# The sample states times q, as products of high and low parts, later in the head's order

## The chip, the cores and the metric

The kernel runs on one core of one Trainium2 chip. The metric is the time of the device for one execution, in microseconds, as the median of several runs. The five engines of the core have queues of their own: TensorE (PE in the rows; its weight loads are listed as PEld), VectorE (DVE), ScalarE (ACT), GpSimd (POOL) and SyncE (SP). Each takes its instructions in program order and meets the others at semaphores.

## The reference

One layer of a decoder: two token mixers side by side (HGRN2 with 8 heads, and RG-LRU), gates that merge them, and a SwiGLU channel mixer, for a prompt of 512 tokens and 8 sample tokens that carry recurrent states. All arrays are float32. The change touches the HGRN2 heads of the sample tokens alone. For each head and each of the 8 samples:

```
S_new = f[:, None] * S0 + k[:, None] * v[None, :]     # 128 x 128 state, per sample and head
o     = q @ S_new                                     # 128 values
o     = o * rsqrt(mean(o * o) + 1e-6) * hg_onorm * silu(og)
```

`S_new` is an output too.

## The kernel before

All activations lie turned, 128 channels on the partitions by T = 520 columns, 512 of the prompt and 8 of the samples. The projections are the bulk of the work. They run with operands split into a high and a low part of type fp32r: ACT copies a block of raw weights to `wh` (`prep`, L320), DVE writes the difference to `wl` (L681), and PE multiplies high by high, high by low and low by high (`ktile`, L1178). A unit is one block of 128 output channels: 8 k-tiles of 6 products of 260 columns, into one of two pairs of banks, `proj(0)` and `proj(1)`. A unit waits until its bank is free (`proj_free`), and may carry other work as fills: `fill[i]` runs behind k-tile 2i + 1, so fill 3 runs behind the last product of the unit, after that product has told of the unit's end (`unit_done`).

A head takes four units (value, q, forget gate, output gate), and the head's own work is spread over them and over the units of the next head: in the turn of head h of the loop (L1355 to L1362, L379 to L417, L872 to L918) the engines end head p = h - 1 and begin head h. Seven turns have a head before them; the eighth head is ended by hand in the first units of the RG-LRU stage (ACT from L516, DVE from L979, PE from L1385).

What is ended of the samples of head p in a turn, and who does it:

- `outer` (PE, L1307), fills 0 and 1 of unit 4h + 2: the products k v of all samples; `sample_states` (DVE, L816): eight steps that make the new states `SS`, four behind each `outer`.
- `sample_out` (PE, L1313), fill 2 of the same unit: 8 products in plain float32, the state of a sample as the weights, its column of q as the one moving column, into 8 columns of the bank `PM`.
- `squares` (ACT, L445 and L446): the squares of the prompt's 512 and of the samples' 8 values, behind both results.
- `state_out` (ACT's queue, L428 and L431): two DMA issues, the prompt's and the samples' states.
- `head_sums` (PE, L1318 and L1319), fill 3: sums over the partitions by a matrix of ones.
- `roots` (ACT, L450 to L454): two logarithms, which tell `a_ln`, and an exponential. `gate_head` (DVE, L827) and what follows use them.

On ACT there stand between `state_out` and `roots` the copy that splits the next unit's weights (L320) and the Sigmoid of the forget gate (L410); behind `roots` stands the copy of the turned values (L414). In unit 4h + 3 PE turns the values in fill 0 (L1243), then runs `score(h, 0)` in fill 1 (L1264, 128 columns), which waits for `a_ln` of head p and for the gates of head h from DVE, then `score(h, 1)` in fill 2, which waits for the copy of the turned values, and `score(h, 2)` in fill 3.

In the eighth head the unit behind `head_sums` waits for `proj(1)`, which DVE frees in `gelu` (L953) behind ACT's Tanh (L483); `gate_sums` (L1381) waits for the roots of the eighth head and for DVE's convolution.

Of the kernel before, what the change touches and what calls it, by code (L numbers as in the profile page):

```python
# [5 lines left out]
F32 = mybir.dt.float32  # L6
F32R = mybir.dt.float32r
U8 = mybir.dt.uint8
ALU = mybir.AluOpType
AF = mybir.ActivationFunctionType  # L10
MUL, ADD, SUB = ALU.mult, ALU.add, ALU.subtract

P = 128
# [63 lines left out]
def hybrid_decoder(nc, x_prompt, x_sample, x_turned, state_hgrn, w_in, lru_w_a, lru_w_x, w_branch_a, w_branch_b, w_out,  # L77
                   w_ffn_in, w_ffn_out, params_in, hst_in, cst_in, ident_in, masks_in,
                   y_p, y_s, hg_p, hg_s, h_rows, c_rows):
    with ExitStack() as ctx:  # L80
        def sb(name, shape, dt=F32):
            return ctx.enter_context(nc.sbuf_tensor(name, shape, dt))
# [3 lines left out]
        def E(name):  # L86
            if name not in sems:
                sems[name] = ctx.enter_context(nc.semaphore(name))
            return sems[name]
# [15 lines left out]
        eps = sb("eps", [P, 1])  # L105
        rt = sb("rt", [P, 2 * NB])
        stk = sb("stk", [P, 2, 3 * NB], F32R)
        sel = sb("sel", [3 * NB, NB])
        cst = sb("cst", [P, NH, 3 * NB])
        hst = sb("hst", [P, NH, NB])  # L110
# [53 lines left out]
        NS = 3 * NB  # L164
        spare = acts[:, 60:64].rearrange("p a t -> p (a t)")
        VBD, STOK = spare[0:NS, 0:NB * P], spare[0:NS, NB * P:(NB + 2) * P]
        QS = extra[:, 1280:1280 + NB]
        TOFF = {}
        at = 0
        for b in (2, 4, 8, 16, 32, 64, 128):  # L170
# [139 lines left out]
        def _(eng):  # L310
# [68 lines left out]
            def hg_steps(h, prev):  # L379


                if prev:
                    prep(4 * h + 1, 1)
                    eng.wait_ge(E("unit_done"), 4 * h)
                    eng.wait_ge(E("d_f"), h)
                    act(halves(SIG), proj(1), AF.Sigmoid).then_inc(E("a_sg"), 1)

                prep(4 * h + 2, 2)
                if not prev:
                    exponentials()  # L390
                eng.wait_ge(E("unit_done"), 4 * h + 1)
                if prev:
                    sample_rows(h - 1)
                act(halves(VT), proj(0), AF.Copy).then_inc(posted(0), 1)
                if prev:
                    turned_keys(h - 1)

                prep(4 * h + 3, 3)
                eng.wait_ge(E("unit_done"), 4 * h + 2)
                if prev:  # L400
                    eng.wait_ge(posted(1), 2 * h)
                act(halves(SIG), proj(1), AF.Sigmoid).then_inc(E("a_sq"), 1)
                if prev:
                    squares(h - 1)
                    state_out(h - 1)

                prep(4 * h + 4, 0)
                eng.wait_ge(E("unit_done"), 4 * h + 3)
                eng.wait_ge(posted(1), 2 * h + 1)
                act(halves(SIG), proj(0), AF.Sigmoid).then_inc(posted(2), 1)  # L410
                if prev:
                    roots(h - 1)
                eng.wait_ge(E("p_vt"), h + 1)
                act(VTOK, SA, AF.Copy).then_inc(E("a_vt"), 1)  # L414
                if prev:
                    out_high(h - 1)
                    state_in(h)  # L417
# [23 lines left out]

            def squares(h):
                eng.wait_ge(E("p_os"), h + 1)
                eng.wait_ge(E("p_so"), h + 1)
                ch.link(act(SQ[:, 0:TP], PO, AF.Square))  # L445
                act(SQ[:, TP:T], PM[:, 0:NB], AF.Square).then_inc(E("a_square"), 1)  # L446

            def roots(h):
                eng.wait_ge(E("p_ones"), h + 1)
                ch.link(act(SQ[:, 0:TP], SB, AF.Ln, bias=eps[:, 0:1], scale=1.0 / P))  # L450
                act(SQ[:, TP:T], PM[:, NB:2 * NB], AF.Ln, bias=eps[:, 0:1], scale=1.0 / P).then_inc(E("a_ln"), 1)
                ch.wait()
                eng.wait_ge(E("a_ln"), h + 1)
                act(SQ, SQ, AF.Exp, scale=-0.5).then_inc(E("a_rs"), 1)  # L454
# [5 lines left out]
            hg_steps(0, False)  # L460
            eng.dma_start(SS, state_hgrn[0, :, 0].rearrange("b k v -> k b v")).then_inc(E("st_in"), 16)
            with eng.Fori(1, NH) as h:
                ch.begin(h - 1, 2)
                hg_steps(h, True)
                ch.end(NH - 1)

# [60 lines left out]
            eng.wait_ge(E("p_os"), NH)  # L527
            squares_of_ly(0)
            prep(u0 + 3, 3)
            squares(h)  # L530
            state_out(h)
            gelu_tanh(0)
# [138 lines left out]
        def _(eng):  # L671
# [139 lines left out]
            def sample_states(h):  # L811
                eng.wait_ge(E("st_in"), h * 16 + 16)
                for k, bank in enumerate((PM, SB)):
# [5 lines left out]
                            ch.link(o)  # L819
                    o.then_inc(E("d_half"), 1)  # L820

            def gate_head(h):

                eng.wait_ge(E("a_ln"), h + 1)
                eng.wait_ge(E("a_ohi"), h)
                eng.wait_ge(E("d_olo"), h)
                ch.link(stt(O1[:, 0:TP], PO, PRM(R_ON), SOG[:, 0:TP], MUL, MUL))  # L827
                stt(O1[:, TP:T], PM[:, 0:NB], PRM(R_ON), SOG[:, TP:T], MUL, MUL).then_inc(E("d_o1"), 1)

            def norm_head(h):  # L830
                ch.wait()
# [40 lines left out]
            def hg_steps(h, prev):  # L872

                if prev:
                    prep(4 * h + 1, 1)
                    level(h - 1, 4)
                    stack_samples(h - 1)
                    out_gate(h - 1)
                    level(h - 1, 5)
                    level(h - 1, 6)  # L880
                    level(h - 1, 7)

                prep(4 * h + 2, 2)
                if not prev:
                    lower_bound()
                if prev:
                    level(h - 1, 8)
                    sample_values(h - 1)
                    chunk_states(h - 1)

                prep(4 * h + 3, 3)
                if prev:
                    sample_states(h - 1)
                    eng.wait_ge(E("p_os"), h)
                eng.wait_ge(E("a_sq"), h + 1)
                tt(halves(QP), proj(1), halves(SIG), MUL).then_inc(posted(1), 1)

                if not prev:
                    softplus()
                prep(4 * h + 4, 0)  # L900
                eng.wait_ge(posted(0), 2 * h + 2)
                eng.wait_ge(posted(1), 2 * h + 1)
                if prev:
                    eng.wait_ge(E("p_so"), h)
                ch.link(cp(QS, QP[:, TP:T]))
                lbs = lambda a: lb[:, a:a + 1] if isinstance(a, int) else lb[:, bass.ds(a, 1)]
                ch.then_wait(ts(FF, SIG, lbs(h + NH), lbs(h), MUL, ADD))
                ts(KS, FF, -1.0, 1.0, MUL, ADD).then_inc(E("d_f"), 1)  # L908
                eng.wait_ge(E("d_f"), h + 1)
                if prev:  # L910
                    gate_head(h - 1)
                level(h, 1)
                if prev:
                    norm_head(h - 1)
                level(h, 2)
                if prev:
                    head_low(h - 1)
                level(h, 3)  # L918
# [71 lines left out]
            conv(0)  # L990
            prep(u0 + 3, 3)
            sample_states(h)
            gelu_inner(0)
            gelu(0)
            gate_head(h)
# [173 lines left out]
        def _(eng):  # L1169
# [138 lines left out]
                    .then_inc(E("p_outer"), 1)  # L1308

            def sample_out(h):  # L1310
                eng.wait_ge(E("d_half"), h * 2 + 2)
                for b in range(NB):
                    o = mm(PM[:, b:b + 1], SS[:, b, :], QS[:, b:b + 1], start=True, stop=True)  # L1313
                o.then_inc(E("p_so"), 1)

            def head_sums(h):
                eng.wait_ge(E("a_square"), h + 1)
                mm(SB, ones[:], SQ[:, 0:TP], start=True, stop=True)  # L1318
                mm(PM[:, NB:2 * NB], ones[:], SQ[:, TP:T], start=True, stop=True).then_inc(E("p_ones"), 1)  # L1319

            def half_unit(s, hf, after=None):
                eng.wait_ge(E("lo_ready"), s + 1)
# [28 lines left out]
            def hg_steps(h, prev):  # L1351
                p = h - 1
                if not prev:
                    first_units()
                else:  # L1355
                    unit(4 * h, 0, XN, {k: [lambda k=k: score(p, k + 3)] for k in range(4)}, free=2 * h)
                    unit(4 * h + 1, 1, XN, {0: [lambda: score(p, 7), lambda: turn_sample(p)], 1: [lambda: turn_keys(p)],
                                            2: [lambda: key_values(p)], 3: [lambda: out_scores(p)]}, free=2 * h)
                unit(4 * h + 2, 2, XN, {0: [lambda: out_states(p), lambda: outer(p, 0)], 1: [lambda: outer(p, 1)],
                                        2: [lambda: sample_out(p)], 3: [lambda: head_sums(p)]} if prev else None, free=2 * h + 1)  # L1360
                unit(4 * h + 3, 3, XN, {0: [lambda: turn_values(h, prev)], 1: [lambda: score(h, 0, prev)],
                                        2: [lambda: score(h, 1)], 3: [lambda: score(h, 2)]}, free=2 * h + 1)  # L1362

            hg_steps(0, False)
# [3 lines left out]
            def gate_sums(n):  # L1368
# [10 lines left out]
                for a, bank in enumerate((pr, pi)):  # L1379
                    for hf in range(2):  # L1380
# [6 lines left out]
            unit(u0 + 1, 1, XN, {0: [lambda: score(h, 7), lambda: turn_sample(h)], 1: [lambda: turn_keys(h)],  # L1387
                                 2: [lambda: key_values(h)], 3: [lambda: out_scores(h)]}, free=v)
            unit(u0 + 2, 2, XN, {0: [lambda: out_states(h), lambda: outer(h, 0)], 1: [lambda: outer(h, 1)],
                                 2: [lambda: sample_out(h)], 3: [lambda: head_sums(h)]}, free=v + 1)  # L1390
            unit(u0 + 3, 3, XN, {2: [lambda: gate_sums(0)]}, free=v + 1)
            with eng.Fori(1, Q_LRU) as i:
                u0, v = i * 4 + 4 * G_LRU, i * 2 + 2 * G_LRU
                unit(u0, 0, XN, {1: [lambda: gate_sums((i - 1, 1))]}, free=v)
# [143 lines left out]
```

## Time and profile before

| | us |
|---|---|
| median of 3 runs (1084.15 to 1084.93) | 1084.79 |
| the profiled execution, its own time | 1083.09 |
| its span, from the first to the last instruction | 1081.3 |
| PE busy in it | 1049.4 |
| DVE busy in it | 570.6 |
| ACT busy in it | 430.4 |
| mean granted clock of PE, as a share | 0.993 |

Busy time counts an engine while an instruction of it runs; issuing a DMA, waiting and branching don't count. Times in rows are from the span's start. In a timeline, records of one line that follow each other are merged into one row: the start of the first, the time to the end of the last, and their number; records of PE overlap, so the start of the next row tells more of the pace than the length. Brackets give the idle time of the engine before the row and what ended it. The granted clock is the share that the chip allowed PE in a stretch, 1.00 or 0.50 at one moment.

### The profile page before, as it was taken

What the parts mean: (1) busy time and instruction counts of PE and PEld (TensorE: products, weight loads), DVE (VectorE), ACT (ScalarE), POOL (GpSimd) and SP (SyncE); (2) the same over time, 40 slices, a digit from 0 to 9 for tenths busy, and PEclk for the clock granted to TensorE, in tenths of its full rate; (3) what the DMA queues carried; (4) which work ended last, traced back from release to release, by engine and by line L of the source; (5) the groups of instructions that cost most, each with busy time, mean ns of one, the idle gap of its engine ahead of it and who ended that gap; (6) DMA issues with size and microseconds to landing.
All of it is one profiled execution on the core that took longest, in us unless ns stands there. A gap on an engine that the chain in (4) does not pass through costs nothing.

```text
span 1081.3 us, 21621 instructions
## 1 busy us (share of the span) xinstructions
PE 1049.4 (97%) x8530; PEld 1031.0 (95%) x8530; DVE 570.6 (53%) x1026; ACT 430.4 (40%) x586; POOL 1.4 (0%) x6
## 2 busy tenths in 40 slices
PE   6999999999999999999999997899999999999997
PEld 6999999999998899999999997799999999999997
DVE  5756655765665988633333333755545445422223
ACT  6443542444344888522222234732232332322222
POOL 0000000000000000000000000000000000000000
PEclk9999999999999999999999999999999999999999
DMA  7322232232222332333323343033233233133322
GB/s 216 98 81 78 80 99 73 85 99 80 80 88 67 89 87 83 94 87 97 94 82 95 97 158 98 20 98 90 85 97 96 78 97 92 55 92 96 95 78 79
DMA packets 182567, 98.23 MB, mean 91 GB/s; under 512 B 3784, under 2 KB 181192, under 8 KB 182408
## 3 DMA queue, kind: packets, MB, share of 16 engines
q1 hardware_dynamic: 164376, 88.62, 27.9%
q10 hardware_dynamic: 18080, 9.04, 2.8%
q8 instruction: 21, 0.34, 0.1%
q0 software_dynamic: 80, 0.15, 0.0%
q14 instruction: 10, 0.08, 0.0%
HBM read 90.79 MB, written 7.00 MB: 90 GB/s over the span
## 4 chain that ended last, share of the span: by engine, by line
PE 92%; DVE 3%; ACT 2%; DMA 1%; issue 1%; SPq 0%; DVEq 0%; ACTq 0%
PE proj L1178 79%; PE pr L1264 5%; DMA tmp<-in_x_prompt 1%; PE pi L1313 1%; PE pr L1318 1%; PE pr L1381 1%; PE pr L1287 1%; PE pi L1295 1%; PE pi L1381 1%; PE pi L1301 0%; ACT wh L320 0%; PE proj L1328 0%; DVE tmp L1077 0%; DVE acts L1065 0%; DVE raw L1157 0%
## 5 line engine op out<-in xcount | busy, mean ns | idle before, releaser
L1178 PE MATMUL proj<-acts,wh 128*128 128x260 f32 x4864 | 796.9, 286 | 11.1 <-DVE acts L1065 9.3
L1178 PEld LDWEIGHTS proj<-acts,wh 128*128 128x128 f32 x4864 | 668.7, 189 | 18.0 <-DVE acts L1065 10.9
L1178 PE MATMUL proj<-acts,wl 128*128 128x260 f32 x2432 | 490.7, 283 | 0.0
L1178 PEld LDWEIGHTS proj<-acts,wl 128*128 128x128 f32 x2432 | 375.5, 189 | 0.0
L681 DVE TENSOR_TENSOR wl<-raw,wh 128x1024 fp32r<-128x1024 f32 (+2 forms) x164 | 190.9, 1164 | 273.4 <-ACT wh L320 273.3
L320 ACT ACTIVATE wh<-raw 128x1024 fp32r<-128x1024 f32 (+2 forms) x164 | 165.8, 1011 | 355.7 <-PE proj L1178 352.5
L1264 PE MATMUL pr<-tmp 128*128 128x64 f32 (+1 forms) x512 | 65.8, 271 | 0.1
L1264 PEld LDWEIGHTS pr<-tmp 128*128 128x128 f32 x512 | 62.5, 191 | 0.9 <-DVE tmp L908 0.3
L766 DVE TENSOR_TENSOR tmp<-tmp 128x256 f32<-128x256 f32 x56 | 23.7, 423 | 24.4 <-PE pr L1264 24.3
L637 ACT ACTIVATE acts<-tmp 128x520 f32 (+1 forms) x21 | 13.5, 641 | 42.4 <-DVE tmp L1125 42.4
L634 ACT ACTIVATE tmp<-tmp 128x520 f32<-128x520 f32 x21 | 13.5, 641 | 40.0 <-DVE tmp L1116 40.0
L778 DVE COPY_PREDICATED tmp<-masks,pr 128x256 f32<-128x256 uint8 x56 | 29.0, 518 | 0.0
L445 ACT ACTIVATE tmp<-pi 128x512 f32<-128x512 f32 x8 | 4.8, 599 | 56.2 <-PE pi L1313 56.2
L1128 DVE TENSOR_TENSOR acts<-tmp,acts 128x520 f32 (+1 forms) x21 | 14.7, 700 | 23.0 <-ACT acts L637 23.0
L690 DVE TENSOR_TENSOR extra<-extra 128x520 f32<-128x520 f32 x14 | 9.8, 698 | 27.1 <-ACT extra L598 21.0
L768 DVE TENSOR_TENSOR tmp<-tmp 128x256 f32<-128x256 f32 x56 | 23.5, 420 | 0.0
L1118 DVE TENSOR_TENSOR tmp<-tmp 128x520 f32<-128x520 f32 x21 | 14.7, 700 | 14.9 <-ACT tmp L634 14.9
L932 DVE SCALAR_TENSOR_TENSOR tmp<-tmp,prm 128x552 f32<-128x552 f32 x24 | 19.1, 794 | 4.3 <-ACT tmp L512 3.6
L1044 DVE TENSOR_TENSOR tmp<-proj,tmp 128x520 f32<-128x520 f32 x8 | 5.6, 701 | 27.5 <-PE proj L1178 27.5
L1037 DVE TENSOR_TENSOR tmp<-proj,tmp 128x520 f32<-128x520 f32 x8 | 5.6, 700 | 24.3 <-PE proj L1178 24.1
L1313 PEld LDWEIGHTS pi<-extra,tmp 128*128 128x128 f32 x128 | 15.0, 191 | 1.0 <-DVE tmp L816 1.0
L598 ACT ACTIVATE extra<-proj 128x520 f32<-128x520 f32 x8 | 4.8, 606 | 27.4 <-PE proj L1178 27.4
(220 smaller groups left out, 747.3 us busy)
## 6 DMA issues: line engine op xcount, KB each, us to landing
raw<-in_w_in SPq DMA_DIRECT2D x64, 512.0 KB, 4.0
raw<-in_w_ffn_in SPq DMA_DIRECT2D x44, 512.0 KB, 3.7
raw<-in_w_ffn_out SPq DMA_DIRECT2D x16, 384.0 KB, 3.4
raw<-in_w_ffn_out SPq DMA_DIRECT2D x16, 320.0 KB, 3.2
tmp<-in_state_hgrn ACTq DMA_DIRECT2D x8, 512.0 KB, 4.1
out<-tmp ACTq DMA_DIRECT2D x8, 512.0 KB, 3.2
raw<-in_w_branch_a SPq DMA_DIRECT2D x8, 512.0 KB, 3.7
raw<-in_w_branch_b SPq DMA_DIRECT2D x8, 512.0 KB, 3.7
```

What stands on the lines that cost most here:

```text
L320: act(wh[:, s % 2, 0:nk], raw[:, s, 0:nk], AF.Copy).then_inc(E("hi_ready"), 1)
L681: tt(wl[:, s % 2, 0:nk], raw[:, s, 0:nk], wh[:, s % 2, 0:nk].bitcast(F32), SUB).then_inc(E("lo_ready"), 1)
L766: ch.link(tt(q2, q2, tb[:, :, 0:1].to_broadcast([P, n, b]), MUL))
L768: tt(k1, k1, tb[:, :, 1:2].to_broadcast([P, n, b]), MUL).then_inc(E("d_L"), 1)
L778: eng.copy_predicated(cols_of(AT, hs)[:, :, 1, :], mask(i).rearrange(v, b=hs), bank[:, 0:TP // 2].rearrange(v, b=hs)).then_inc(E("d_take"), 1)
L932: ch.link(stt(XF, XP[:, j:j + NX - (CW - 1)], w(j), XF, MUL, ADD))
L1118: ch.then_wait(tt(U(2), U(0), U(1), MUL))
L1128: tt(lo_of(HD, j), U(3), hi_of(HD, j).bitcast(F32), SUB).then_inc(E("d_hlo"), 1)
L1178: o = mm(pp[par][:, hf, 0:TH], w, x[:, hf * TH:(hf + 1) * TH], start=start and n == 0, stop=stop and n == 2)
L1264: o = mm(bank[:, k * n:(k + 1) * n], KS[:, k * P:(k + 1) * P], rhs, start=True, stop=True)
L1313: o = mm(PM[:, b:b + 1], SS[:, b, :], QS[:, b:b + 1], start=True, stop=True)
L1381: o = mm(bank[:, hf, 0:TH], wblock(2 * bb + a), XC[:, hf * TH:(hf + 1) * TH], start=True, stop=True)
```

## The change

The new states are split: ACT copies them to `SSH` (fp32r) in two halves, each behind its half of `sample_states`, and ahead of the Sigmoid of q; DVE writes the rest to `SSL`. q of the samples is split likewise into the two columns of `qs`. `sample_out` then is 16 products in fp32r: for each sample `SSH` and `SSL` as the weights, both columns moving, added up in a pair of columns of `PM`; DVE adds the pair (`sample_sum`) to `SO`, which the small Square and the gate read.

The order changes too. `sample_out` moves from fill 2 of unit 4h + 2 to fill 3, behind `head_sums`; the sums of the samples become a step of their own (`sample_sums`), in fill 0 of unit 4h + 3. The large Square no longer waits for `sample_out`; the small Square waits for `sample_sum`, and stands where it stood, ahead of `state_out`. The eighth head is changed in the same way.

```diff
+        qs = sb("qs", [P, NB, 2], F32R)
...
-        QS = extra[:, 1280:1280 + NB]
+        SSH, SSL = (acts[:, a:a + 2].rearrange("p a t -> p (a t)")[:, 0:NB * P].rearrange("p (b v) -> p b v", b=NB)
+                    for a in (48, 50))
+        QHI, QLO = qs[:, :, 0], qs[:, :, 1]
+        SO = extra[:, 1280:1280 + NB]
+        SPAIR = PM[:, 0:2 * NB].rearrange("p (b n) -> p b n", n=2)
+        SSUM = PM[:, 2 * NB:3 * NB]
...
                 prep(4 * h + 3, 3)
+                if prev:
+                    states_high(h - 1)
                 eng.wait_ge(E("unit_done"), 4 * h + 2)
                 if prev:
                     eng.wait_ge(posted(1), 2 * h)
...
             def squares(h):
                 eng.wait_ge(E("p_os"), h + 1)
-                eng.wait_ge(E("p_so"), h + 1)
-                ch.link(act(SQ[:, 0:TP], PO, AF.Square))
-                act(SQ[:, TP:T], PM[:, 0:NB], AF.Square).then_inc(E("a_square"), 1)
+                act(SQ[:, 0:TP], PO, AF.Square).then_inc(E("a_square"), 1)
+                eng.wait_ge(E("d_so"), h + 1)
+                act(SQ[:, TP:T], SO, AF.Square).then_inc(E("a_ssq"), 1)
+
+            def states_high(h):
+                for k in range(2):
+                    eng.wait_ge(E("d_half"), 2 * h + 1 + k)
+                    act(SSH[:, 4 * k:4 * k + 4], SS[:, 4 * k:4 * k + 4], AF.Copy).then_inc(E("a_sh"), 1)
...
                 eng.wait_ge(E("p_ones"), h + 1)
                 ch.link(act(SQ[:, 0:TP], SB, AF.Ln, bias=eps[:, 0:1], scale=1.0 / P))
-                act(SQ[:, TP:T], PM[:, NB:2 * NB], AF.Ln, bias=eps[:, 0:1], scale=1.0 / P).then_inc(E("a_ln"), 1)
+                act(SQ[:, TP:T], SSUM, AF.Ln, bias=eps[:, 0:1], scale=1.0 / P).then_inc(E("a_ln"), 1)
...
             prep(u0 + 3, 3)
+            states_high(h)
             squares(h)
             state_out(h)
             gelu_tanh(0)
...
+            def states_low(h):
+                for k in range(2):
+                    b = slice(4 * k, 4 * k + 4)
+                    eng.wait_ge(E("a_sh"), 2 * h + 1 + k)
+                    tt(SSL[:, b], SS[:, b], SSH[:, b].bitcast(F32), SUB).then_inc(E("d_sl"), 1)
+
+            def sample_sum(h):
+                eng.wait_ge(E("p_so"), h + 1)
+                eng.tensor_reduce(SO, SPAIR, mybir.AxisListType.X, ADD).then_inc(E("d_so"), 1)
...
-                stt(O1[:, TP:T], PM[:, 0:NB], PRM(R_ON), SOG[:, TP:T], MUL, MUL).then_inc(E("d_o1"), 1)
+                stt(O1[:, TP:T], SO, PRM(R_ON), SOG[:, TP:T], MUL, MUL).then_inc(E("d_o1"), 1)
...
                 if prev:
                     sample_states(h - 1)
+                    states_low(h - 1)
                     eng.wait_ge(E("p_os"), h)
                 eng.wait_ge(E("a_sq"), h + 1)
                 tt(halves(QP), proj(1), halves(SIG), MUL).then_inc(posted(1), 1)
...
+                if prev:
+                    sample_sum(h - 1)
                 prep(4 * h + 4, 0)
                 eng.wait_ge(posted(0), 2 * h + 2)
                 eng.wait_ge(posted(1), 2 * h + 1)
-                if prev:
-                    eng.wait_ge(E("p_so"), h)
-                ch.link(cp(QS, QP[:, TP:T]))
+                ch.link(cp(QHI, QP[:, TP:T]))
                 lbs = lambda a: lb[:, a:a + 1] if isinstance(a, int) else lb[:, bass.ds(a, 1)]
                 ch.then_wait(ts(FF, SIG, lbs(h + NH), lbs(h), MUL, ADD))
+                tt(QLO, QP[:, TP:T], QHI.bitcast(F32), SUB)
                 ts(KS, FF, -1.0, 1.0, MUL, ADD).then_inc(E("d_f"), 1)
...
             sample_states(h)
+            states_low(h)
+            sample_sum(h)
             gelu_inner(0)
             gelu(0)
...
             def sample_out(h):
-                eng.wait_ge(E("d_half"), h * 2 + 2)
+                eng.wait_ge(E("d_sl"), h * 2 + 2)
                 for b in range(NB):
-                    o = mm(PM[:, b:b + 1], SS[:, b, :], QS[:, b:b + 1], start=True, stop=True)
+                    for n, w in enumerate((SSH, SSL)):
+                        o = mm(SPAIR[:, b, :], w[:, b, :], qs[:, b, :], start=n == 0, stop=n == 1)
                 o.then_inc(E("p_so"), 1)
 
             def head_sums(h):
                 eng.wait_ge(E("a_square"), h + 1)
                 mm(SB, ones[:], SQ[:, 0:TP], start=True, stop=True)
-                mm(PM[:, NB:2 * NB], ones[:], SQ[:, TP:T], start=True, stop=True).then_inc(E("p_ones"), 1)
+
+            def sample_sums(h):
+                eng.wait_ge(E("a_ssq"), h + 1)
+                mm(SSUM, ones[:], SQ[:, TP:T], start=True, stop=True).then_inc(E("p_ones"), 1)
...
                 unit(4 * h + 2, 2, XN, {0: [lambda: out_states(p), lambda: outer(p, 0)], 1: [lambda: outer(p, 1)],
-                                        2: [lambda: sample_out(p)], 3: [lambda: head_sums(p)]} if prev else None, free=2 * h + 1)
-                unit(4 * h + 3, 3, XN, {0: [lambda: turn_values(h, prev)], 1: [lambda: score(h, 0, prev)],
+                                        3: [lambda: head_sums(p), lambda: sample_out(p)]} if prev else None, free=2 * h + 1)
+                unit(4 * h + 3, 3, XN, {0: ([lambda: sample_sums(p)] if prev else []) + [lambda: turn_values(h, prev)], 1: [lambda: score(h, 0, prev)],
                                         2: [lambda: score(h, 1)], 3: [lambda: score(h, 2)]}, free=2 * h + 1)
...
             unit(u0 + 2, 2, XN, {0: [lambda: out_states(h), lambda: outer(h, 0)], 1: [lambda: outer(h, 1)],
-                                 2: [lambda: sample_out(h)], 3: [lambda: head_sums(h)]}, free=v + 1)
-            unit(u0 + 3, 3, XN, {2: [lambda: gate_sums(0)]}, free=v + 1)
+                                 3: [lambda: head_sums(h), lambda: sample_out(h)]}, free=v + 1)
+            unit(u0 + 3, 3, XN, {0: [lambda: sample_sums(h)], 2: [lambda: gate_sums(0)]}, free=v + 1)
```

## Rows read from the trace of the kernel before

**Rows 1.** Head of the page: span, and busy time of each engine.
```profile
span 1081.3 us, 21621 instructions
PE 1049.4 (97%) x8530; PEld 1031.0 (95%) x8530; DVE 570.6 (53%) x1026; ACT 430.4 (40%) x586; POOL 1.4 (0%) x6
```

**Rows 2.** Groups of PE by form, the whole span: busy, mean ns | idle before, releaser.
```profile
L1313 PE MATMUL pi<-extra,tmp 128*128 128x1 f32 x128 | 14.8, 245 | 0.8 <-DVE tmp L816 0.8
```

**Rows 3.** Timeline of PE, one turn: start us, length us, instructions.
```profile
108.67 1.84 PE L1313 MATMUL pi<-extra,tmp 128*128 128x1 f32 x16
110.37 0.72 PE L1178 MATMUL proj<-acts,wh 128*128 128x260 f32 x4
...
111.17 0.64 PE L1178 MATMUL proj<-acts,wh 128*128 128x260 f32 x4
...
111.89 1.02 PE L1318 MATMUL pr<-tmp,ones 128*128 128x512 f32 x2
112.75 0.28 PE L1319 MATMUL pi<-tmp,ones 128*128 128x8 f32 x2
112.89 0.71 PE L1178 MATMUL proj<-acts,wh 128*128 128x260 f32 x4
...
116.27 1.05 PE L1264 MATMUL pr<-tmp 128*128 128x128 f32 x8
...
118.60 1.00 PE L1264 MATMUL pr<-tmp 128*128 128x64 f32 x8
```

**Rows 4.** Timeline of weight loads (PEld), two narrow stretches of the same turn.
```profile
110.34 0.19 PEld L1178 LDWEIGHTS proj<-acts,wh 128*128 128x128 f32 x1
...
110.45 0.19 PEld L1178 LDWEIGHTS proj<-acts,wh 128*128 128x128 f32 x1
```

**Rows 5.** Timeline of ACT, the same turn; in brackets the idle time before, and its releaser.
```profile
110.61 0.60 ACT L445 ACTIVATE tmp<-pi 128x512 f32<-128x512 f32 x1 [7.25 <-PE pi L1313]
...
111.33 0.38 ACTq L431 DMA_DIRECT2D out<-tmp  x1
112.15 1.06 ACT L320 ACTIVATE wh<-raw 128x1024 fp32r<-128x1024 f32 x1 [0.88 <-PE proj L1178]
...
115.61 0.26 ACT L451 ACTIVATE tmp<-pi,eps 128x8 f32<-128x8 f32 x1
...
117.78 0.58 ACT L414 ACTIVATE tmp<-pr 128x512 f32<-128x512 f32 x1
```

**Rows 6.** Timeline of DVE, the same turn.
```profile
107.22 1.12 DVE L816 SCALAR_TENSOR_TENSOR tmp<-tmp,pr 128x128 f32<-128x128 f32 x4 [0.93 <-PE pr L1307]
...
113.24 1.23 DVE L681 TENSOR_TENSOR wl<-raw,wh 128x1024 fp32r<-128x1024 f32 x1 [4.29 <-ACT wh L320]
...
117.36 0.69 DVE L756 TENSOR_TENSOR tmp<-tmp 128x512 f32<-128x512 f32 x1 [0.53 <-PE pr L1264]
```

**Rows 7.** Timeline of PE, ACT and DVE around the eighth head's sample states.
```profile
337.20 1.95 PE L1313 MATMUL pi<-extra,tmp 128*128 128x1 f32 x16 [0.84 <-DVE tmp L816]
...
343.10 0.73 PE L1178 MATMUL proj<-acts,wh 128*128 128x260 f32 x4
...
355.80 1.68 PE L1381 MATMUL pr<-tmp 128*128 128x260 f32 x4 [2.00 <-DVE tmp L936]
...
340.20 0.64 ACT L483 ACTIVATE tmp<-tmp 128x520 f32<-128x520 f32 x1 [0.30 <-issue]
...
343.28 0.69 ACT L450 ACTIVATE tmp<-pr,eps 128x512 f32<-128x512 f32 x1 [1.14 <-PE pi L1319]
...
340.87 0.70 DVE L953 SCALAR_TENSOR_TENSOR tmp<-tmp,proj 128x520 f32<-128x520 f32 x1 [3.12 <-ACT tmp L483]
```

**Rows 8.** Stretches: us, then PE, PEld, DVE, ACT, POOL busy, granted clock, DMA share, GB/s.
```profile
339.20:342.60 3.40, 3.40 (x14) 2.88 (x14) 0.70 (x1) 2.58 (x4) 0.00 (x0) 0.50 0.54 173
355.80:359.40 3.60, 3.60 (x10) 2.90 (x11) 3.53 (x9) 2.56 (x4) 0.00 (x0) 0.56 0.00 0
698.00:702.00 4.00, 2.76 (x23) 2.55 (x22) 2.13 (x3) 3.96 (x6) 0.00 (x0) 1.00 0.43 128
```

More of the change, by code:

```diff
@@ L462, in _ @@
             with eng.Fori(1, NH) as h:
-                ch.begin(h - 1, 2)
+                ch.begin(h - 1, 1)
                 hg_steps(h, True)
```

## The prediction

> **What bounds the kernel now.** Read the head of the page first: TensorE (PE) is busy for 97% of a span of 1081.3 us, so whatever lengthens PE's own queue, or makes it wait, is paid in full, and work on other engines costs something only where PE waits for it [rows 1]. Next come the groups of instructions, for the product that is changed: 128 records over eight heads, 16 a head, and PE idle ahead of them for 0.8 us in all [rows 2]. So the wait that the old order has at this product is small. The rest is read from the timeline of one turn of the head loop, which the other turns repeat: PE's rows around the changed products [rows 3], the weight loads where the old product ends [rows 4], then ScalarE (ACT) and VectorE (DVE) in the same 15 us [rows 5, 6], and last the eighth head, which is written out after the loop [rows 7], with the clock granted to PE after a wait [rows 8]. The reader is to see two things in them. PE has no gap in this turn. And ACT is nearly as tight: from the load-splitting copy at 112.15 to the copy of the turned values at 117.78 it hardly rests, and the logarithms that PE waits for at 116.27 end at 115.87 [rows 3, 5].
>
> **The product itself.** Before: 8 products in plain fp32 of one column, each of two records, so 16. After: 16 products in fp32r of two columns, one record each if they go as the projections do. Before, the block runs from 108.67 to the next projection at 110.37, 1.70 us, its last record ending at 1.84 [rows 3]. With one column there is nothing to stream, so the price is the weight load. Two fp32r loads that follow the block begin 0.11 us apart, 110.34 and 110.45, about as the 16 of the block do (1.70 / 16), so I price an fp32r load as an fp32 load: 16 x 0.11 = 1.8 us, no gain [rows 4]. Bounds: 0.12 each, if the pace of a 260-column product holds (12 of them in 1.52 us, the first one late), 1.9 us; from below, half a load, 0.9 us, by nothing that a row shows.
> The Trainium skill ("TensorE: Matmul & The Clock Gate", sections on LDWEIGHTS and on the weight-path modes) makes a load cost its 128 columns over 1.2 GHz, an estimated 107 ns, in agreement with the 0.11 us here, but says that a fast load comes on for 128 weights of a type other than FP32, about 2x measured, while for fp32 it lists no win; whether fp32r counts as FP32 it does not say. By it the block would be 0.9 us in place of 1.8.
> One switch between kinds goes: the four projections behind the block at 110.37 take 0.72 us, four in the middle of a stretch 0.64 [rows 3]. One fill less gives back some 0.08 us a head; I take -0.7 us for eight heads.
>
> **The other added work.** DVE gets two differences of 128x512 (0.69 us each by the row of that size) and a sum and a difference of 8 columns (nearest row: ACT's logarithm of 8 columns, 0.26 [rows 5]; I take 0.2, bounds 0.1 and 0.3); it has just finished the states at 108.34 and idles until 113.24, so the large ones lie beside other work [rows 6]. ACT gets two copies of 128x512, 0.6 us each [rows 5], in an idle stretch that ended only at 110.61. If that cover were gone they would cost 2.6 us a head.
>
> **What is moved, and what stands behind it.** The move costs, not the work. The small Square of ACT now waits for DVE's sum, which waits for the product, which now comes after the unit's last projection. ACT takes its instructions in order, so behind that Square stand two DMA issues (the states out), the copy that splits the next weights, the Sigmoid of the forget gate, both logarithms and the copy of the turned values; PE needs the logarithms for `score(h, 0)` and the copy for `score(h, 1)`. Times for the turn of rows 3:
> - PE skips the block at 108.67 and has done the last projection at 108.67 + 1.52 = 110.2. ACT: states done at 107.22 + 1.12 = 108.34; copy, Sigmoid and large Square behind it, 0.6 each, end near 110.2. PE may wait here for 0 to 0.3 us; I take 0.1.
> - `head_sums` 0.86 (111.89 to 112.75), then 1.8 for the product: unit 4h+3 starts at 113.0, where it started at 112.89. For PE this is a draw.
> - The product lands 0.14 after that (1.84 against 1.70), near 113.1; the sum takes 0.2 and each hand-over 0.1 (110.51 to 110.61 is one): small Square at 113.45.
> - From the start of the Square that heads this group to the end of the second DMA issue went 110.61 to 111.71, 1.10 us [rows 5]. These hid under a wait for PE until 112.15. Now nothing hides them: the copy starts at about 114.6, 2.45 late. That issues hold ACT is seen in the eighth head, where the Tanh at 340.20 has 0.30 us of idle put down to "issue" [rows 7].
> - Behind it ACT has no slack to speak of, so the logarithms end at 115.87 + 2.45 = 118.3 and the turned values at 118.36 + 2.45 = 120.8. PE wanted them at 116.27 and 118.60: slack 0.40 and 0.24. After a hand-over of 0.1, `score(h, 1)` is 2.3 us late, nearly all of it spent idle ahead of `score(h, 0)`. DVE's path to the same product starts from the same copy and is taken to follow with it.
> - Seven turns have a previous head: 7 x 2.3 = 16.1 us. Bounds for one: 1.3 if the two issues took no time of ACT, 2.9 if the head's sums wait 0.3, the sum takes 0.3 and the loads 0.12.
>
> **The eighth head.** PE's 0.84 us wait at 337.20 goes from its place, but `head_sums` now waits for copy, copy and Square, until about 338.5; plus 0.86 and 1.8 is 341.2, landing at 341.4. The sum stands ahead of DVE's two gelu steps, and the small Square and the issues ahead of ACT's Tanh: sum 341.7, Tanh at 342.8 to 343.4, second gelu step (0.70) at 344.1; it frees the bank that the next unit needs. So that unit starts at 344.2, not 343.10 [rows 7]. The sample's sum over ones comes 1.5 us into that unit (at most 2.6 at the low clock, an estimate from the 1.6 us that a fall costs in all, below), so the logarithm that began at 343.28 begins at 346.0 to 347.1. The ACT chain behind it ends at the gate products at 355.80, for which PE waits 2.00 us already; it shifts by the same 2.7 to 3.8. I take 3.3; bounds 1 (if only the bank counts) and 5.
>
> **The clock.** In 339.2:342.6 the granted clock was 0.50, the lower of its two levels, after a wait of 0.84 and the thin block; in 355.8:359.4 it was 0.56 on the mean after a wait of 2.00; in 698:702, with 1.24 us idle (2.76 busy of 4.00), it stayed 1.00 [rows 7, 8]. The same stretch from the block to unit 4h+3 took 5.90 us in the eighth head (337.20 to 343.10) and 4.22 in the turn of rows 3, so a fall costs some 1.6 us. The new wait of 2.0 to 2.2 us is like the one that was followed by a fall; I take 4 falls in 7 turns, 6 us, bounds 0 and 11.
> The Trainium skill (same page, section on a second failure mode of the clock gate) tells of a kernel that pays for the clock again and again through small idles of PE between groups of products; the fall behind the wait of 2.00 us agrees with it, the wait of 1.24 us without one does not.
>
> **Sum.** 16.1 + 3.3 + 6 - 0.7 = 24.7 us. The profiled execution took 1083.09, 1.79 more than its span; the median of the runs is 1084.79, 1.70 above it. So 1107.8 beside the profile, 1109.5 beside the median.
>
> **Rivals.**
> - *The hold-up is shorter:* the issues slip in beside the wait, 1.3 a turn, few falls: 9.1 + 2 + 1.6 - 0.7 = 12, so 1097. Against it: the Tanh's 0.30 us of "issue". Chance 0.13.
> - *The loads get cheap:* 0.9 a head off the block, from PE's time and from ACT's chain alike: 24.7 - 7.2 = 17.5, so 1102. Against it: rows 4. Chance 0.08.
> - *The hold-up never reaches PE, and the kernel is not slower:* then only the gains count, the 0.84 wait and its slow stretch of 1.6 in the eighth head, and 0.7: 3.1 us, so 1081.7. Its place is ACT's copy at 112.15; it decides from the point where that copy starts less than 0.3 us late. For it: only a few instructions of 8 columns are new on the chain. Against it: the product itself, 1.8 us behind the unit's end, and 1.10 of issues. Chance 0.08, of which 0.03 comes out within the measurement.
> - *The change doesn't give one record for a product:* with two passes each, 32 loads, 1.8 a head more on PE and on ACT's chain: 24.7 + 14.4, so 1124. Against it: the projections of the same type have one. Chance 0.05.
> - *The clock falls in every turn, or the turns wait longer:* 24.7 + 5 + 4, so 1118. Chance 0.1.
>
> **How the numbers follow.** The forecast has 0.56, with its own range of 1102 to 1116. The range takes in the shorter hold-up and the cheap loads below, and most of the falls above: 1096 to 1118. A difference under 0.2% is not told from none here. Slower is everything but the third rival: 0.92, same 0.03, faster 0.05.
>
> **What would show it.** Right: the copy of the next weights on ACT starts some 1.2 us after the small Square; seven gaps of about 2 us on PE ahead of the 128x128 scores, ended by ACT's logarithm; 128 records for the product; stretches at 0.50 in some turns; the unit after the eighth head's product waits for the gelu step. Wrong: no gap ahead of the scores (then ACT had slack that I don't see), a block much shorter than 1.7 us, or gaps of 1 us.

## The result

The changed kernel takes 1101.82 us in the median of 5 runs (1101.01 to 1103.19); the kernel before took 1084.79 beside it. The ratio is 1.0171, 95% interval 1.0157 to 1.0184: slower by 18.5 us (17.0 to 20.0). The forecast was 24.7 slower, from the mechanism that the trace shows; what was too large is above all the term for falls of PE's clock, none of which came in the turns. One execution of experiment 1 below, at 1470.59 us with a mean granted clock of 0.65, is left out of its ratio.

**The waits of PE**, after the change, longest first (line waited at <- who ended it: us in total, times, longest):

```profile
PE pr L1292 <- ACT tmp L464: 11.8, 7, 1.7
PE proj L1206 <- DVE acts L1093: 9.0, 5, 7.1
PE proj L1257 <- DVE extra L712: 5.9, 1, 5.9
PE proj L1206 <- DVE tmp L979: 3.8, 2, 2.7
...
PE pr L1413 <- DVE tmp L962: 1.9, 2, 1.7
...
PE pr L1347 <- ACT tmp L452: 0.6, 1, 0.6
```

The first line is new: seven waits of `score(h, 0)` (L1292) for the second logarithm (L464). So is the fourth: 2.67 is the unit behind the product in the eighth head, which waits for the second gelu step, and 1.18 comes later in that head's end. The wait ahead of the product [rows 2] is gone. The second and third lines belong to other stages and are about as before.

**PE in one turn** of the loop (start us, length us; 128x2 is the changed product):

```profile
112.82 0.65 PE L1206 MATMUL proj<-acts,wh 128*128 128x260 f32 x4
...
114.25 1.06 PE L1347 MATMUL pr<-tmp,ones 128*128 128x512 f32 x2
114.75 2.24 PE L1342 MATMUL pi<-qs,acts 128*128 128x2 f32 x16
116.86 0.73 PE L1206 MATMUL proj<-acts,wh 128*128 128x260 f32 x4
...
118.38 0.28 PE L1351 MATMUL pi<-tmp,ones 128*128 128x8 f32 x2
118.52 0.63 PE L1271 MATMUL pr<-ident,tmp 128*128 128x128 f32 x4
...
120.18 0.40 PE L1206 MATMUL proj<-acts,wl 128*128 128x260 f32 x2
122.26 1.13 PE L1292 MATMUL pr<-tmp 128*128 128x128 f32 x8 [1.68 <-ACT tmp L464]
...
124.76 1.08 PE L1292 MATMUL pr<-tmp 128*128 128x64 f32 x8
```

**Weight loads of the product** in that turn:

```profile
114.73 0.19 PEld L1342 LDWEIGHTS pi<-qs,acts 128*128 128x128 f32 x1 [0.24 <-issue]
115.16 1.75 PEld L1342 LDWEIGHTS pi<-qs,acts 128*128 128x128 f32 x15 [0.24 <-issue]
```

**ACT in the same turn:**

```profile
113.55 0.59 ACT L452 ACTIVATE tmp<-pi 128x512 f32<-128x512 f32 x1
117.24 0.21 ACT L454 ACTIVATE tmp<-extra 128x8 f32<-128x8 f32 x1 [3.10 <-DVE extra L844]
117.38 0.36 ACTq L436 DMA_DIRECT2D out<-tmp  x1
117.84 0.39 ACTq L439 DMA_DIRECT2D out<-tmp  x1
118.41 1.06 ACT L326 ACTIVATE wh<-raw 128x1024 fp32r<-128x1024 f32 x1 [0.96 <-issue]
...
121.86 0.26 ACT L464 ACTIVATE tmp<-pi,eps 128x8 f32<-128x8 f32 x1
```

**DVE in the same turn:**

```profile
117.03 0.17 DVE L844 TENSOR_REDUCE extra<-pi 128x8 f32<-128x16 f32 x1 [2.54 <-PE pi L1342]
119.50 1.23 DVE L695 TENSOR_TENSOR wl<-raw,wh 128x1024 fp32r<-128x1024 f32 x1 [2.29 <-ACT wh L326]
...
121.38 0.42 DVE L934 TENSOR_SCALAR tmp<-tmp 128x520 f32<-128x520 f32 x1
```

Read PE, ACT and DVE against each other. The large Square (L452) ends at 114.14; ACT then stands for 3.10 us until DVE's sum of the pairs releases the small Square (L454) at 117.24. The copy of the next weights (L326), which could have begun when the unit's last projection ended near 114.4, begins at 118.41, 1.17 behind the small Square, 0.96 of it put down to the issues. The logarithms end at 122.12, and PE, done with its k-tiles at 120.58, goes on at 122.26. DVE's gates (L934), which `score(h, 0)` needs as well, end at 121.80, only 0.32 sooner, and they too come from behind the late copy: DVE's split of the weights (L695) waits 2.29 us for it. Before, the logarithms were done 0.40 us before PE came [rows 3, 5].

**The clock** behind this wait, and the wait of 2.67 us in the eighth head with the clock behind it (rows with a colon are stretches, with the columns of rows 8):

```profile
122.30:126.00 3.70, 3.70 (x31) 3.60 (x32) 2.83 (x6) 2.81 (x4) 0.00 (x0) 1.00 0.46 132
...
360.42 1.21 PE L1206 MATMUL proj<-acts,wh 128*128 128x260 f32 x4 [2.67 <-DVE tmp L979]
...
360.20:363.70 3.50, 3.28 (x15) 3.31 (x16) 0.07 (x1) 0.72 (x2) 0.00 (x0) 0.51 0.29 90
```

Behind the waits of the other six turns the granted clock is 1.00 as well.

**By stages**, from the starts of `score(0, 0)`, `score(7, 0)` and the later gate products of the eighth head's end (the fourth group of L1381, L1413 after) in both timelines:

| stretch | before | after | difference |
|---|---|---|---|
| start of the span to `score(0, 0)` | 40.35 | 42.38 | 2.03 |
| to `score(7, 0)`, seven turns | 265.53 | 279.87 | 14.34 |
| eighth head, to the fourth group of gate products | 78.25 | 81.68 | 3.43 |
| the rest | 697.18 | 697.49 | 0.31 |
| span | 1081.3 | 1101.4 | 20.1 |

The first line is not of the change: among all the kernels here, whose code in that stretch differs by one DVE difference of 8 columns at most, it lay between 39.85 and 43.35. It was over 42 in the four traces in which the granted clock was 0.50 from 24.0 to 25.7 us (the changed kernel and experiments 1, 3 and 4), and at most 41.44 in the other six. Without it 18.1 us are left, beside 18.5 of the ratio.

### The profile page after: what moved, and what is told of

It reads as the page before. It is cut to its first block, busy times and chain, and to the rows that moved or that the text cites. A ratio compares the mean times of both kernels' runs of the same rounds, so it can differ in the third digit from the quotient of the medians.

```text
span 1101.4 us, 21661 instructions
## 1 busy us (share of the span) xinstructions
PE 1051.0 (95%) x8530; PEld 1030.9 (94%) x8530; DVE 583.1 (53%) x1058; ACT 440.7 (40%) x602; POOL 1.4 (0%) x6
## 4 chain that ended last, share of the span: by engine, by line
PE 87%; ACT 4%; DVE 3%; issue 2%; DMA 1%; ACTq 1%; SPq 0%; DVEq 0%
PE proj L1206 75%; PE pr L1292 5%; DMA tmp<-in_x_prompt 1%; PE pi L1342 1%; ACT L463 1%; PE pr L1347 1%; PE pr L1315 1%; PE pi L1323 1%; ACT wh L326 1%; ACT tmp L463 0%; PE pi L1329 0%; PE proj L1360 0%; PE pr L1413 0%; PE pi L1413 0%; ACT tmp L418 0%
## 5 line engine op out<-in xcount | busy, mean ns | idle before, releaser
L695 DVE TENSOR_TENSOR wl<-raw,wh 128x1024 fp32r<-128x1024 f32 (+2 forms) x164 | 190.9, 1164 | 260.1 <-ACT wh L326 259.9
L326 ACT ACTIVATE wh<-raw 128x1024 fp32r<-128x1024 f32 (+2 forms) x164 | 165.8, 1011 | 356.9 <-PE proj L1206 346.7
L1292 PE MATMUL pr<-tmp 128*128 128x64 f32 (+1 forms) x512 | 67.0, 273 | 12.0 <-ACT tmp L464 11.8
L1292 PEld LDWEIGHTS pr<-tmp 128*128 128x128 f32 x512 | 62.3, 191 | 14.9 <-DVE tmp L934 13.5
L459 ACT ACTIVATE acts<-tmp 128x512 fp32r<-128x512 f32 x16 | 10.1, 633 | 36.9 <-DVE tmp L830 36.9
L1342 PEld LDWEIGHTS pi<-qs,acts 128*128 128x128 f32 x128 | 15.5, 192 | 3.8 <-issue 3.8
L1342 PE MATMUL pi<-qs,acts 128*128 128x2 f32 x128 | 17.9, 270 | 0.0
```

The costliest lines, as they stand in the source:

```text
L326: act(wh[:, s % 2, 0:nk], raw[:, s, 0:nk], AF.Copy).then_inc(E("hi_ready"), 1)
L695: tt(wl[:, s % 2, 0:nk], raw[:, s, 0:nk], wh[:, s % 2, 0:nk].bitcast(F32), SUB).then_inc(E("lo_ready"), 1)
L1292: o = mm(bank[:, k * n:(k + 1) * n], KS[:, k * P:(k + 1) * P], rhs, start=True, stop=True)
L1342: o = mm(SPAIR[:, b, :], w[:, b, :], qs[:, b, :], start=n == 0, stop=n == 1)
```

## The experiments

H stands for the theory of the prediction (the late product holds ACT's queue), P for the rival that the products in parts and the splitting cost the time, Q for the rival that DVE is what is held. Times are medians; the kernel before took 1084.31 beside the first four and 1084.58 beside the last four.

**1. The small Square behind the Sigmoid, in the loop alone.** On ACT, in the turn (comments in the cuts of code are added here):

```diff
                 if prev:
-                    squares(h - 1)          # large, wait, small
+                    squares(h - 1)          # large alone
                     state_out(h - 1)
                 prep(4 * h + 4, 0)
...
                 if prev:
+                    sample_squares(h - 1)   # wait, small
                     roots(h - 1)
```

> The changed kernel, but in the seven turns of the loop the small Square of ACT stands behind the Sigmoid of the forget gate, and the two issues of the states behind the large Square; products, sums and their place on PE stay as changed, and so does the eighth head. Theory H (the late product holds ACT's queue): the seven gaps of 1.7 us on PE ahead of score(h, 0) go, 7 x 2.08 = 14.6 us, about 1087. Rival P (the products in parts and the splitting are what costs): stays at 1102. Rival Q (it is DVE that is held, by the sum that stands ahead of its split of the weights): the gaps stay, ended by DVE, at most a third of the 14.6 comes back.

Measured 1087.2 us; the ratio to the kernel before is 1.0032 (1.0019 to 1.0046), 14.6 less than the changed kernel. Seven turns take 265.59 us, before 265.53. ACT in a turn:

```profile
110.73 0.36 ACTq L437 DMA_DIRECT2D out<-tmp  x1
110.99 0.59 ACT L410 ACTIVATE tmp<-proj 128x520 f32<-128x520 f32 x1
111.18 0.39 ACTq L440 DMA_DIRECT2D out<-tmp  x1
111.47 0.59 ACT L453 ACTIVATE tmp<-pi 128x512 f32<-128x512 f32 x1
112.44 1.06 ACT L326 ACTIVATE wh<-raw 128x1024 fp32r<-128x1024 f32 x1 [0.37 <-PE proj L1210]
113.40 0.59 ACT L418 ACTIVATE tmp<-proj 128x520 f32<-128x520 f32 x1
115.17 0.21 ACT L457 ACTIVATE tmp<-extra 128x8 f32<-128x8 f32 x1 [1.18 <-DVE extra L848]
```

The copy of the weights again waits for PE (0.37), not for the issues, and the small Square still waits 1.18 us for DVE, now with neither the copy nor the Sigmoid behind it; the logarithms end at 117.54, and PE comes to `score(h, 0)` at 118.36 without a wait. The product, its place on PE and DVE's queue are those of the changed kernel, and the loss is gone: H holds in the loop, P and Q fall there.

**2. The eighth head alone.** The small Square goes behind the Tanh, and DVE's sum behind the gelu steps:

```diff
             squares(h)                      # ACT; large alone
             state_out(h)
             gelu_tanh(0)
+            sample_squares(h)
             roots(h)
...
-            sample_sum(h)                   # DVE
             gelu_inner(0)
             gelu(0)
+            sample_sum(h)
```

> The changed kernel, but in the eighth head alone the small Square stands behind the Tanh and DVE's sum behind its two gelu steps. H: the unit behind the product no longer waits 2.67 us for the gelu step, the logarithm starts some 4 us sooner, the gate products follow; 3 to 4 us less than the changed kernel, about 1098, and the seven gaps of 1.7 us stay. P: no difference, 1102.

Measured 1097.09 us, ratio 1.012 (1.0103 to 1.0138), 4.7 less than the changed kernel. In the trace the stretch of the eighth head takes 79.00 in place of 81.68, 2.7 less, where 3 to 4 were expected; what the medians show beyond that lies within the spread of the start. The wait of 2.67 us is gone, the seven in the loop stay at 1.68 to 1.72.

**3. Both.**

> Both reorderings at once, in the loop and in the eighth head. H: 1102 - 14.6 - 3.5 = 1083.7, the kernel before to within 0.3%, since the 16 loads cost PE the same in either type; the one gain left is a switch between kinds of product less in each head, 0.7 us. P: above 1095.

Measured 1082.95 us (12 runs), ratio 0.9988 (0.9977 to 0.9999). By stages it is no faster than before: the seven turns take 265.57 us (before 265.53), the eighth head 78.72 (78.25), the rest 697.42 (697.18). The interval leaves 1 out by a hundredth of a per cent, but no stage shows a gain, and the start of the span alone spreads by 3 us; so I take it as the same. In the turns, all the work that the change adds, the 16 products in parts, both splits, and the sums, costs nothing that can be measured, once nothing waits behind it. The eighth head is a less clean comparison: its trace has one fall of the clock (0.50 in 343.90:347.20) where the kernel before has two [rows 8], and two waits that the kernel before does not have, 1.08 us for DVE's split of the weights and 1.17 for a gelu step. The expected 0.7 us from one switch between kinds less is not seen: a turn takes 37.93 against 37.92.

**4. The move alone**, with the old product. From the kernel before: 8 plain products of one column, no splits and no sum on DVE, but `sample_out` behind `head_sums`, and the small Square and its sum over ones set apart (`head_sums` also waits for the states, whose bank it overwrites):

```diff
-    2: [lambda: sample_out(p)], 3: [lambda: head_sums(p)]
+    3: [lambda: head_sums(p), lambda: sample_out(p)]        # unit 4h + 2
+    0: [lambda: sample_sums(p), lambda: turn_values(h)]     # unit 4h + 3
```

> The kernel before with the move alone: the product stays 8 plain fp32 products of one column, without splitting and without DVE's sum, but goes behind the sums of the head, and the small Square and the samples' sum over ones are set apart as in the changed kernel. H: the hold-up is there in full but for the sum of DVE (0.2 us a turn): 7 x 1.9 + 3.4 = 16.7, about 1101. P: 1085.

Measured 1101.34 us, ratio 1.0153 (1.0134 to 1.0173). Its waits of PE:

```profile
PE pr L1264 <- ACT tmp L451: 10.8, 7, 1.6
...
PE proj L1178 <- DVE tmp L953: 2.5, 1, 2.5
```

The same seven waits for the logarithm and the same wait for the gelu step, with the old arithmetic. Seven turns take 278.64 us, 1.87 a turn over before, expected 1.9. This run and the third one settle it from both sides in the turns: the place costs, the arithmetic doesn't.

**5. The issues ahead of the small Square.**

```diff
                     squares(h - 1)          # large alone
                     state_out(h - 1)
+                    sample_squares(h - 1)
```

> The changed kernel, but the two issues of the states stand ahead of the small Square, behind the large one, in the loop and in the eighth head; the small Square still stands ahead of the copy of the next weights. If the issues hold ACT's queue for 1.1 us, as H has it: the copy follows the small Square by 0.2 instead of 1.17, the gaps shrink from 1.7 to 0.7, 7 x 1.0 + 0.9 = 8 us less, about 1094. If the issues run beside ACT's instructions: no difference, 1102.

Measured 1093.69 us, ratio 1.0082 (1.0064 to 1.01), 8.1 less than the changed kernel; a turn takes 38.99 in place of 40.00. By stages it is 7.05 less in the seven turns, as expected, and 0.3 less in the eighth head, where 0.9 was expected; what the medians show beyond that is within the spread of the start. ACT:

```profile
109.88 0.39 ACTq L440 DMA_DIRECT2D out<-tmp  x1
110.17 0.59 ACT L453 ACTIVATE tmp<-pi 128x512 f32<-128x512 f32 x1
113.86 0.21 ACT L457 ACTIVATE tmp<-extra 128x8 f32<-128x8 f32 x1 [3.10 <-DVE extra L848]
114.02 1.06 ACT L326 ACTIVATE wh<-raw 128x1024 fp32r<-128x1024 f32 x1
```

Now the copy starts 0.16 behind the small Square. Of the 2.05 us that a turn had lost, 1.0 was the two issues, which hold ACT while it has nothing to wait for, and the rest the wait itself.

**6. The products in parts in their old place**, fill 2, in the loop and in the eighth head, the small Square as changed:

```diff
-    3: [lambda: head_sums(p), lambda: sample_out(p)]
+    2: [lambda: sample_out(p)], 3: [lambda: head_sums(p)]
```

> The changed kernel with the products in parts put back to their old place, fill 2, ahead of the sums of the head; the small Square and the samples' sum stay apart as changed. H: the products now wait for DVE's second difference (at 109.8 on the clock of rows 3, against 108.67), a gap of 1.1 to 1.2 ahead of them in each turn, and the gap ahead of score(h, 0) goes: 8 + 3 us over the kernel before, about 1096, if the clock stays up. If a wait right ahead of the thin block lets the clock fall, as in the eighth head before (0.84, then 0.50 granted): 1.6 us more in each turn, up to 1107. P: 1102, without gaps.

Measured 1103.57 us, ratio 1.0171 (1.0153 to 1.019): as slow as the changed kernel, in another way: the time is near the one that P gave, but P had no gaps. One turn in the timeline of PE:

```profile
152.79 1.95 PE L1342 MATMUL pi<-qs,acts 128*128 128x2 f32 x16 [0.96 <-DVE acts L840]
154.60 1.20 PE L1206 MATMUL proj<-acts,wh 128*128 128x260 f32 x4
155.59 0.64 PE L1206 MATMUL proj<-acts,wl 128*128 128x260 f32 x2
```

The stretches before and behind the end of the thin block (us, busy of PE, PEld, DVE, ACT, POOL, granted clock, DMA share, GB/s):

```profile
150.00:154.60 4.60, 3.64 (x30) 3.33 (x29) 3.02 (x7) 1.61 (x3) 0.00 (x0) 1.00 0.14 42
154.70:158.00 3.30, 3.30 (x14) 2.96 (x14) 0.17 (x1) 0.59 (x2) 0.00 (x0) 0.50 0.49 149
```

A wait of 0.96 for DVE's second difference, then the thin block (the 16 records of two columns), then the projections at the lower level of the clock. That came in six of the seven turns, which take 40.6 to 40.8 us; the one without takes 39.13. So a fall costs 1.5 to 1.7 us, as the prediction had it, and the wait alone, 1.2 over the 37.92 of before, would have been the smaller loss.

**7 and 8. Longer waits**, to see when the clock falls. Behind the issues ACT makes one or two copies of 128x512 that nothing reads; all else is the changed kernel:

```diff
                     squares(h - 1)
                     state_out(h - 1)
+                    for z in range(1):      # 2 in the other
+                        act(acts[:, 52 + 2 * z:54 + 2 * z] ..., SCH, AF.Copy)
```

> The changed kernel with one idle copy of 128x512 on ACT behind the issues in each of the seven turns, which lengthens the wait of PE ahead of score(h, 0) by 0.5 us to 2.2. Time by the longer wait alone 7 x 0.53 = 3.7, about 1105.5. If a wait over 2.0 is followed by a fall of the granted clock, as at 355.8 in the kernel before: 0.50 behind several of the seven, 1.6 us each. If the falls come from something else: 1.00 throughout the loop.

> The same with two idle copies: the wait goes to 2.7 us, 7 x 1.06 = 7.4, about 1109 by the wait alone. If long waits let the clock fall: 0.50 behind nearly all of the seven, 1.6 us each, up to 1120. If not: 1.00 throughout the loop.

Measured 1109.05 and 1111.22 us, in one run each. The waits ahead of `score(h, 0)` are 2.05 to 2.09 and 2.57 to 2.65. The stretches behind the first two of them in the kernel with one copy (columns as above):

```profile
80.80:84.00 3.20, 3.20 (x17) 3.20 (x17) 2.05 (x4) 1.96 (x4) 0.00 (x0) 0.50 0.40 121
122.00:125.20 3.20, 3.20 (x28) 3.09 (x28) 2.62 (x5) 2.30 (x4) 0.00 (x0) 1.00 0.53 150
```

And those behind the second and the third in the kernel with two:

```profile
124.00:127.30 3.30, 2.98 (x14) 3.02 (x15) 1.79 (x4) 2.57 (x5) 0.00 (x0) 0.50 0.59 159
166.60:170.00 3.40, 3.40 (x29) 3.29 (x30) 2.64 (x5) 2.51 (x4) 0.00 (x0) 1.00 0.50 142
```

With 2.07 us of waiting the clock fell behind four of the seven waits, every other one (three of these falls lie in turns, which take 41.8 us, the others 40.4; the fourth comes at `score(7, 0)`, in the stretch of the eighth head), with 2.6 behind the first two alone (42.2 and 42.3 against 40.9). Both expectations are half right: the clock can fall behind waits of this length, where it fell behind none of the fourteen of 1.68 to 1.72 in the changed kernel and in experiment 2; but a longer one does not do so more often, and equal waits come out differently. What else decides isn't settled by these runs.

## Why the prediction was right, and where its sizes were off

- *The bound and the place.* Right: PE waits in seven turns, ahead of `score(h, 0)`, for the second logarithm, held by the queue behind the small Square. Experiments 1 and 4 show it.
- *The product.* Right: 128 records, and loads 0.11 apart in either type; experiment 3 shows that in the turns it costs nothing. In the rows above the second load begins 0.43 behind the first, and so it does in experiment 4 with plain fp32; the others follow at 0.11. The fast weight load that the Trainium skill ("TensorE: Matmul & The Clock Gate", the section on the weight-path modes) ties to types other than FP32 does not appear with fp32r: fifteen loads take from 115.16 to the next projection at 116.86. The rival of cheap loads falls, and so does that of two passes for a product.
- *The turn.* Forecast 2.3 us, measured 2.05. The steps that were too long: PE's last two k-tiles were put at 1.52 with 0.1 of waiting, and went through in 1.43 without (112.82 to 114.25; the late first product belonged to the fill that went); and the hand-overs were 0.04 (117.20 to 117.24) rather than 0.1. So the small Square came 4.4 us after PE passed the old place, not 4.8. Of the 2.05, 1.68 are listed as the wait. A wait is counted from the end of the last product, and without one the next row begins before that end (112.89 against 113.03 in [rows 3]), so it costs some 0.15 more; and `score(h, 1)` follows 2.50 behind `score(h, 0)` (122.26 to 124.76) in place of 2.33. The issues were well sized: 1.17 from the small Square to the copy, forecast 1.15, and experiment 5 gives 1.0 of it back. That leaves a loss of 1.04 a turn with the issues out of the way, where the prediction's lower bound was 1.3.
- *The eighth head.* Forecast 3.3, measured 3.4 over its stretch. The unit behind the product waits for the gelu step as described (2.67 us) and starts 0.95 later, counted from `score(7, 0)`, forecast 1.1; `head_sums` waits for the large Square 0.56, and experiment 2 gives most of it back. The agreement is in part luck, since the clock and later waits have a share in it. After the change the clock falls once in this stretch, behind the wait of 2.67; before, it fell twice [rows 8]. And PE has two waits that it did not have, 1.14 for DVE's split of the weights at 370.99 and 1.18 for a gelu step at 381.90, which the prediction does not name.
- *The switch between kinds.* Forecast a gain of 0.7, measured none (experiment 3). `head_sums` and the product take 2.61 us together (114.25 to 116.86), where 0.86 and 1.70 were 2.56 apart, and 2.55 in experiment 4, where both are of one kind. So most of the 0.08 that the fill gave back was lost again; that the first product of the other kind is what costs it is likely, not shown.
- *The clock.* This term of the sum was mis-sized. It put four falls on seven waits of 2.0 to 2.2, 6 us, because the one wait of 2.00 before had been followed by a fall; the waits came out at 1.68, the clock fell behind none of the seven, and the stretches at 0.50 that were named as a sign did not come. Experiments 6 to 8 show that the price of a fall, 1.6, was about right (1.3 to 1.7). In experiment 7, with the waits of the length that was forecast, four of seven fell, the forecast's own count; but with 2.6 only two did, so the wait's length alone doesn't say whether one comes, and one case was too few to forecast from. The bounds, none to seven, held.

Sum in place of sum: 14.3 + 3.4 + 0 + 0 and 0.3 in the rest, against 16.1 + 3.3 + 6 - 0.7. The measured 1101.82 lies just under the forecast's own range of 1102 to 1116 and inside the whole one, which had been stretched down for the rivals. It is also the time of the rival of cheap loads, 1102, though the loads were not cheap: here the traces tell the mechanisms apart, not the time. The rival in which the issues slip in beside the wait falls with experiment 5; the one in which the hold-up never reaches PE falls with the seven waits, and the one in which the clock falls in every turn with the granted 1.00 behind all seven.

## What to carry to other kernels

When a small step is moved later, list what stands behind its consumer in the consumer's queue, DMA issues among it, and compare how late that becomes with the slack at the next place where the bound engine needs it: here 2.1 us against 0.4 and 0.24. An instruction of 8 columns that waits is as long as its wait; putting it behind the work that others need gave back the loss, to within what can be measured, without touching the arithmetic. And price a new wait on PE by its length first: that the clock falls as well is a risk to put in the range rather than in the sum, unless runs of the same pattern show it, as experiment 6 does with six falls in seven turns.

## What the runs showed of the hardware

- 16 fp32r products of two columns and 8 plain fp32 products of one column (16 records) cost PE the same, about 0.11 us a record, and the loads of 128 weights begin 0.11 apart in both. In the place behind `head_sums` the second load comes 0.43 behind the first, in both.
- Two DMA issues on ACT's queue hold ACT for about 1.0 us when nothing else does (0.96 before the copy at 118.41; 1.0 a turn in experiment 5); under a wait for PE or DVE the same two cost nothing.
- The lower level of the clock followed a wait of 0.96 us with the thin block behind it in six turns of seven, a wait of 2.07 with dense products behind it in four of seven, one of 2.6 in two of seven, and one of 1.68 to 1.72 in none of fourteen. A fall cost 1.3 to 1.7 us each time.
